# Norms between dense products: mean squares kept as columns of tokens instead of rows

**Profile.** How to read it: one execution, slowest core, us unless ns; L and a number is a source line. 1 busy time by engine, 2 the same in 40 slices (tenths; PEclk the granted TensorE clock), 3 DMA queues, 4 the chain that set the end, 5 groups by cost and what they waited for, 6 DMA issues and landing times. The chain is left out here.

```text
span 3011.3 us, 41071 instructions
## 1 busy us (share of the span) xinstructions
PE 2795.8 (93%) x17691; PEld 2224.8 (74%) x17691; DVE 1524.2 (51%) x2122; ACT 874.6 (29%) x1159; POOL 371.4 (12%) x352
## 2 busy tenths in 40 slices
PE   8999999788889999999999999999999569999997
PEld 6888876477766678788887775688887455688886
DVE  5555454566676743555545414462455535462332
ACT  3222233211134222322222425332222334432221
POOL 1111010211010000111100002120121000120110
PEclk9999999899999999999999997999999789999998
DMA  5555531000030113355554220233342200223231
GB/s 147 172 163 163 171 120 51 1 3 3 3 103 18 42 52 99 98 172 160 168 164 151 84 71 1 70 95 105 109 146 84 56 32 29 71 92 98 91 98 56
DMA packets 267445, 272.07 MB, mean 90 GB/s; under 512 B 12751, under 2 KB 248246, under 8 KB 267071
## 3 DMA queue, kind: packets, MB, share of 16 engines
q1 hardware_dynamic: 251904, 207.57, 22.7%
q0 software_dynamic: 15360, 61.87, 6.2%
HBM read 267.32 MB, written 2.10 MB: 89 GB/s over the span
## 5 line engine op out<-in xcount | busy, mean ns | idle before, releaser
L920 DVE TENSOR_TENSOR mix_wl<-ring_raw,mix_wh 128x2048 fp32r<-128x2048 f32 (+2 forms) x66 | 153.1, 2320 | 220.1 <-ACT mix_wh L807 220.0
L707 PE MATMUL mix_ps<-h_mix_hi,mix_wh 128*128 128x512 f32 x624 | 244.1, 391 | 0.0
L709 PE MATMUL mix_ps<-h_mix_lo,mix_wh 128*128 128x512 f32 x624 | 242.8, 389 | 0.0
L807 ACT ACTIVATE mix_wh<-ring_raw 128x2048 fp32r<-128x2048 f32 (+2 forms) x66 | 117.6, 1781 | 212.6 <-PE mix_ps L713 162.1
L707 PE MATMUL ffn_ps<-h_rw_hi,ffn_wh 128*128 128x512 f32 x448 | 175.3, 391 | 0.0
L709 PE MATMUL ffn_ps<-h_rw_lo,ffn_wh 128*128 128x512 f32 x448 | 174.3, 389 | 0.0
L920 DVE TENSOR_TENSOR mlp_wl<-ring_raw,mlp_wh 128x2048 fp32r<-128x2048 f32 (+1 forms) x38 | 96.7, 2545 | 130.4 <-ACT mlp_wh L807 130.4
L920 DVE TENSOR_TENSOR mlp_wl<-mlp_raw,mlp_wh 128x2048 fp32r<-128x2048 f32 x36 | 93.2, 2589 | 134.4 <-ACT mlp_wh L807 134.4
L713 PE MATMUL mix_ps<-h_mix_hi,mix_wl 128*128 128x512 f32 x624 | 154.2, 389 | 0.0
L707 PE MATMUL mlp_ps<-view,mlp_wh 128*128 128x512 f32 x384 | 150.1, 391 | 0.0
L709 PE MATMUL mlp_ps<-view,mlp_wh 128*128 128x512 f32 x384 | 149.5, 389 | 0.0
(11 more groups left out here) (590 smaller groups left out, 6148.7 us busy)
## 6 DMA issues: line engine op xcount, KB each, us to landing
ring_raw<-in_mlp_w SPq DMA_DIRECT2D x32, 1024.0 KB, 5.4
mlp_raw<-in_mlp_w SPq DMA_DIRECT2D x32, 1024.0 KB, 5.4
ffn_sraw<-in_ada_w POOLq DMA_DIRECT2D x34, 768.0 KB, 5.3
ffn_raw<-in_ffn_w_gu SPq DMA_DIRECT2D x44, 512.0 KB, 5.2
ring_raw<-in_ffn_w_gu SPq DMA_DIRECT2D x44, 512.0 KB, 4.8
mix_sraw<-in_ada_w POOLq DMA_DIRECT2D x22, 768.0 KB, 5.2
ring_raw<-in_w_in SPq DMA_DIRECT2D x14, 1024.0 KB, 5.3
ring_raw<-in_a_w_in SPq DMA_DIRECT2D x12, 1024.0 KB, 5.3
```

The lines of the kernel that those rows point to most:

```text
L707: nc.tensor.matmul(ps[:, it.banks[t], :], w(h, k, t), xh[:, k, :], start=it.first and k == it.k0, stop=False)
L709: nc.tensor.matmul(ps[:, it.banks[t], :], w(h, k, t), xl[:, k, :], start=False, stop=False)
L807: nc.scalar.activation(slot(wh, it), slot(raw, it), ACT.Copy).then_inc(hi_ready, 1)
L920: nc.vector.tensor_tensor(slot(wl, it), slot(raw, it), slot(wh, it).bitcast(F32), ALU.subtract)\
```

**Starting point.**

| what | value |
|---|---|
| median of 3 runs | 3014.2 us (3010.8 to 3033.51) |
| profiled execution, its time | 3013.11 us |
| its span | 3011.3 us |
| TensorE matmul (PE) | 2795.8 us busy, 93% |
| TensorE weight load (PEld) | 2224.8 us, 74% |
| VectorE (DVE) | 1524.2 us, 51% |
| ScalarE (ACT) | 874.6 us, 29% |
| GpSimd (POOL) | 371.4 us, 12% |

**Task.**

```python
def rmsnorm(x, g):
    xf = x.astype(jnp.float32)
    y = xf * lax.rsqrt(jnp.mean(xf * xf, axis=-1, keepdims=True) + EPS)
    return (y * g.astype(jnp.float32)).astype(x.dtype)

def sqrelu_mlp(h, w1, w2):
    return jnp.square(jax.nn.relu(h @ w1)) @ w2
```

**Change tried.** A norm's mean squares are kept as a column of 128 tokens for each of the four groups of tokens. For that, the squares become the weights of the matmul and one column of ones streams through it; the root and the reciprocal work on 128x4 elements. A small root is issued earlier, so that ScalarE's table for it is loaded there. Where a product of kind "copy" feeds the norm, ScalarE squares straight from PSUM ahead of the copy. In a norm that is added to the residual, the last addition moves from GpSimd to VectorE.

```diff
                 for g in range(TT):
-                    gs = slice(32 * g, 32 * g + 32)
-                    last = nc.tensor.matmul(sums[gs, 0:P], e.ones[:, 0:32], sq[:, st.square[k] % 3, g * P:(g + 1) * P],
-                                            start=k == 0, stop=k == st.n - 1)
+                    last = nc.tensor.matmul(sums[:, g:g + 1], sq[:, st.square[k] % 3, g * P:(g + 1) * P], e.ones[:, 0:1],
+                                            start=k == 0 and g == 0, stop=k == st.n - 1 and g == TT - 1)
                 last.then_inc(summed, 1)
...
-                    row = e.ident[:, 32 * g:32 * g + 1].to_broadcast([P, P])
-                    last = nc.tensor.matmul(rs[:, g * P:(g + 1) * P], row, sd[:, 1, :], start=True, stop=True)
+                    row = sd[:, 1, g:g + 1].to_broadcast([P, P])
+                    last = nc.tensor.matmul(rs[:, g * P:(g + 1) * P], row, e.ident[:, :], start=True, stop=True)
...
-            def square(st, k):
-                wait_source(act, st, k)
+            def square(st, k, bank=None):
+                if bank is None:
+                    wait_source(act, st, k)
...
-                nc.scalar.activation(sq[:, st.square[k] % 3, :], st.src[:, k, :], ACT.Square).then_inc(squared, 1)
+                src = st.src[:, k, :] if bank is None else ps[:, bank, :]
+                nc.scalar.activation(sq[:, st.square[k] % 3, :], src, ACT.Square).then_inc(squared, 1)
+
+            def root_table(st):
+
+                at = TT + st.order
+                nc.scalar.activation(sd[:, 0, at:at + 1], e.eps[:, :], ACT.Sqrt)
...
                         act.wait_ge(tile_done, it.done[t])
+                        if isinstance(st.feeds, Norm):
+                            square(st.feeds, j, it.banks[t])
...
-                nc.scalar.activation(sd[:, 0, :], sums[:, 0:P], ACT.Sqrt, bias=e.eps[:, 0:1], scale=1.0 / (st.n * P))\
+                nc.scalar.activation(sd[:, 0, 0:TT], sums[:, 0:TT], ACT.Sqrt, bias=e.eps[:, 0:1], scale=1.0 / (st.n * P))\
                     .then_inc(rooted, 1)
...
                     for it in st.items:
+                        if it is st.items[-1] and isinstance(st.feeds, Norm):
+                            root_table(st.feeds)
                         if it.last:
                             take_out(it)
...
                     if st.fed is None:
+                        if st.grown is None:
+                            root_table(st)
                         for k in range(st.n):
                             square(st, k)
...
-                nc.vector.reciprocal(sd[:, 1, :], sd[:, 0, :]).then_inc(inverted, 1)
+                nc.vector.reciprocal(sd[:, 1, 0:TT], sd[:, 0, 0:TT]).then_inc(inverted, 1)
...
-                        if k % 2 == 1:
-                            dve.wait_ge(pieces, st.piece[k - 1])
-                            nc.vector.tensor_tensor(st.onto[:, k - 1, :], st.onto[:, k - 1, :], st.src[:, k - 1, :],
-                                                    ALU.add).then_inc(grown_even, 1)
+                        for j in ((k - 1, k) if k + 1 == st.n else (k - 1,) if k % 2 else ()):
+                            dve.wait_ge(pieces, st.piece[j])
+                            nc.vector.tensor_tensor(st.onto[:, j, :], st.onto[:, j, :], st.src[:, j, :], ALU.add)\
+                                .then_inc(grown_dve, 1)
```

More of the change, by code:

```diff
@@ L439, in lay_out @@
     done, over, act_out, dve_out, uses, merged = (Count() for _ in range(6))
-    squares, norms, pieces, grown_even, grown_odd, his, los_dve, los_pool = (Count() for _ in range(8))
+    squares, norms, pieces, grown_dve, grown_pool, his, los_dve, los_pool = (Count() for _ in range(8))
     taps, saves, halves, sides, columns = (Count() for _ in range(5))
@@ L504, in lay_out @@
             if st.kind == "onto":
-                st.added = [(grown_odd if k % 2 else grown_even).up() for k in range(st.n)]
+                st.pool_adds = [k % 2 == 1 and k + 1 < st.n for k in range(st.n)]
+                st.added = [(grown_pool if st.pool_adds[k] else grown_dve).up() for k in range(st.n)]
         if st.kind == "parts":
@@ L571, in dense @@
                                                      sem("spread"))
-        pieces, grown_even, grown_odd = sem("pieces"), sem("grown_even"), sem("grown_odd")
+        pieces, grown_dve, grown_pool = sem("pieces"), sem("grown_dve"), sem("grown_pool")
         hi_out, lo_dve, lo_pool, saved, steps_done = (sem("hi_out"), sem("lo_dve"), sem("lo_pool"), sem("saved"),
@@ L626, in wait_source @@
                 else:
-                    eng.wait_ge(grown_odd if k % 2 else grown_even, st.grown.added[k])
+                    eng.wait_ge(grown_pool if st.grown.pool_adds[k] else grown_dve, st.grown.added[k])
         @block.sync
@@ L849, in take_out @@
                 if isinstance(st.feeds, Norm):
-                    for j in it.js:
-                        square(st.feeds, j)
+                    if st.kind != "copy":
+                        for j in it.js:
+                            square(st.feeds, j)
                 elif st.feeds is not None:
@@ L1113, in _ @@
                 elif st.kind == "onto":
[L1114 to L1117, removed]
+                    for k in range(st.n):
+                        if st.pool_adds[k]:
+                            pool.wait_ge(pieces, st.piece[k])
+                            nc.gpsimd.tensor_tensor(st.onto[:, k, :], st.onto[:, k, :], st.src[:, k, :], ALU.add)\
+                                .then_inc(grown_pool, 1)
                 if not isinstance(st, Gemm) and st.kind == "parts":
```

**Outcome.** Change in run time: +3.1%.

The kernel takes 3109.6 us (3093.65 to 3121.65) against 3014.1 us before: a ratio of 1.031 with a 95% interval of 1.026 to 1.036, 3% slower. The profiled execution after took 3121.65 us, of which 3119.8 us are its span. It is the slowest of the four, while the profiled execution before is close to its median, so the two traces differ by 108.5 us and the medians by 95 us.

A forecast was written before the change was run, and what follows sets the result against it. TensorE's sums inside the products and each norm's serial chain were taken to set the end. Savings of 22 us against 33 us of added cost gave net 11 us slower: 3025 us, 8 in 10 between 3000 and 3043.

The forecast's parts named there:

- the sums inside the products: Seven norms fed by products, three pairs of tiles inside them: new sums cost 1.0 us more per pair, 21 us.
- the slack in the norms that read the residual: Five norms: TensorE idles 0.33 us per tile, so the other seven tiles each lose only 0.17 us, 6 us.
- root and reciprocal: Twelve norms: over four columns root 0.2 us instead of 0.37, reciprocal 0.1 instead of 0.95, saving 12 us.
- the other savings: Five table loads leave the chain, 6 us; squares from PSUM (two norms) and last addition on VectorE, perhaps 4 us.
- The other side: Weight loads of new sums slip under neighbouring products: most of 21 and 6 us vanishes, time about 2998 us.

**Why the prediction was wrong.**

Forecast were 3025 us, in a range of 3000 to 3043 us; measured were 3109.6 us, 95 us above the kernel before and not 11. The direction was right and the size was not.

- **Main cause, missed: the clock.** The step that failed is that every price was taken at full clock, from sums of the same form that ran between dense products; the sum had no term for what the new form does to the clock in the norms. With the squares as weights and one column streamed through each, TensorE was kept busy and the granted clock still fell from 2.4 to 1.2 GHz for most of the norms' time: the five norms that read the residual grew from 63.7 to 121.2 us, at 0.54 to 0.66 of the clock. With 128 columns through the same weight loads (the wide form) the clock was 1.00 in four of them and they took 76.1 us together. So about 45 of the 57.5 us are the clock; 12.4 us are the longer sums. In the seven norms behind a product the change added 13.2 us, while the wide form added 0.2 us: 13 us of clock again.
- **The sum of it.** The two traces differ by 108.5 us. Some 58 us of that are the clock in the norms; 29.5 us are longer work (12.4 us and 0.2 us in the norms, 16.9 us in the products); 20.0 us lie in the stretch with the mLSTM heads and are not settled. An estimate from all executions agrees: the mean clock was 0.941 at the median of the four after and 0.962 in the profiled one before, and 0.021 of 3110 us is 65 us, if TensorE sets the time throughout. Even without the clock the change would thus have cost some 30 us and not 11.
- **The cause lies in the columns.** With the sums in rows and all other parts of the change kept, the kernel took 3013.9 us beside 3020.5 us of the kernel before; with the columns alone in the kernel before, 3094.0 us. Some 32 us of keep-busy matmuls, added between the column sums and doing nothing else, made the five norms 11.6 us shorter; the kernel got 26 us faster, the rest of it in places that this edit did not touch.
- **Right: the sums inside the products.** Said were 1.0 us more for each pair of tiles, from six matmuls of the same form that cost 0.1 us each. Measured: a pair holds the product up for 1.70 us instead of 0.57 us, and the six long stretches between norms whose clock did not change, which hold 18 of the 21 pairs, are 16.9 us longer in sum.
- **Misread: the slack in the norms that read the residual.** Said was that TensorE idles 0.33 us a tile, so that 0.5 us of longer sums would cost 0.17 us. In the changed kernel, at full clock, a tile takes 1.32 us (1676.40 - 1675.08); before it took 0.99 us (1652.64 - 1651.65). That is 0.33 us more, some 12 us for 35 tiles and not 6 us. The 0.33 us was idle time of the weight loads alone: TensorE's round of sums and keep-busy matmul lasted 0.99 us even where the next square lay ready. These are two tiles of such a norm before; "issue" means that nothing in the trace was waited for, and ScalarE's square waits for TensorE's sums, not the other way round:

```profile
1651.65 0.16 PEld L727 LDWEIGHTS mix_sums<-mix_f,ones 128*32 128x32 f32 x8 [0.33 <-issue]
1651.65 0.42 PE L727 MATMUL mix_sums<-mix_f,ones 128*32 128x128 f32 x8
...
1652.20 0.63 ACT L813 ACTIVATE mix_f<-resid 128x512 f32<-128x512 f32 x1 [0.35 <-PE mix_sums L727]
1652.64 0.43 PE L727 MATMUL mix_sums<-mix_f,ones 128*32 128x128 f32 x8
```

- **Mostly given back: root and reciprocal.** Said were 12 us for twelve norms. The instructions did shrink, from 0.37 + 0.95 to 0.26 + 0.18 us. But the spread of the result stands in TensorE's queue behind three keep-busy matmuls. In the last norm that reads the residual, in the row form, these began at 2648.96 and the spread at 2650.57, 1.61 us later, with the reciprocal as its releaser; in the wide form at full clock the distance is 1.30 us (2649.32 to 2650.62), though the reciprocal was done 0.55 us ahead; after, at half clock, it is 2.70 us. So of some 1 us in this norm 0.3 us was gained at best, and 1.1 us lost with the clock.
- **Smaller: the other savings.** Said were 10 us for five table loads, squares from PSUM and the moved addition. The table loads were indeed issued with the small early root, still five of them at 1.28 us. With all these parts and row sums the kernel gained 6.6 us between the medians, with an interval from nothing to 14 us, which does not decide. Stretch by stretch some 2 to 4 us can be read: the seven norms behind a product took 57.0 us in place of 59.4 us, and the first of the other five 14.9 us in place of 16.3 us, in part because its clock was 1.00 and not 0.90.
- **The other side.** The way out that the prediction named, weight loads that slip under neighbouring products, did not happen: a pair of tiles held the products up for 1.70 us.

Not settled: the stretch with the mLSTM heads is 20.0 us longer in the two profiled executions. Its clock differs in every run (0.83 to 0.96 with column sums, 0.89 and 0.92 with rows), so the change's share of it is not known. The median of the form with 128 columns is 41 us above the kernel before; its norms and products explain 24 us in its profiled execution, whose mean clock of 0.968 was the highest of its four (the others had 0.954 to 0.960).

On the length of the loads, the Trainium skill, "TensorE: Matmul & The Clock Gate", section "LDWEIGHTS (loading the stationary operand)", states that a load's time goes with its columns and not with the contraction. The trace agrees in the direction alone: the row form's load of 128x32 ones took 109 ns, the 128x128 squares 192 ns, so four times the columns took 1.8 times as long; both have the same contraction, so no run here shows the second half.

**What to carry to other kernels.**

Before turning a reduction on TensorE round, so that the data become the weights and one column streams, price both the loads and the clock: here a tile's sums of 0.3 to 0.4 us became 0.8 us at full clock and 1.6 us at half clock. Shortening a link of a chain pays only as far as the next thing in the queue allows; here three keep-busy matmuls, sized for the old chain, took up most of what was saved. Idle time of the weight loads is not slack of TensorE: compare it with the distance from one start to the next where the input lies ready. When busy time grows and the count does not, look at the granted clock of that stretch first.

**What the runs showed of the hardware.**

- A busy TensorE can lose its clock. In one of the norms that read the residual it was busy for all of 20.10 us and was granted 0.66 of its clock, in another 23.81 of 24.20 us at 0.58; the row form before kept 1.00 in the latter, busy for 11.36 of 11.90 us. Just before the fall it ran groups of eight loads of 128x128 in float32, each followed by a matmul of one column, with two passes of a 256-column matmul between the groups. The same loads with 128 columns behind each kept 1.00, and so did the one-column form with six such passes between the groups, except in the first norm (0.84 and 0.77).
- The Trainium skill, "TensorE: Matmul & The Clock Gate", section "Why this matters for your kernels", advises to keep TensorE busy and to avoid idle gaps between bursts if the throughput is to stay up. By that advice alone these norms should have kept their clock; the measurement differs, and it decides.
- The row form does not always keep its clock either: the first norm before had 0.90, and one of the five in the run with the sums back in rows 0.87. No run shows why.
- At full clock a group of eight loads with matmuls took 0.81 us with one column and 0.89 us with 128: the 127 further columns cost 0.08 us behind such loads.
